# A hybrid decoder layer on eight cores: order of splits and products in the tail, whole loads of the first two x blocks

**Profile.** How to read it: one execution, slowest core, us unless ns; L and a number is a source line. 1 busy time by engine, 2 the same in 40 slices (tenths; PEclk the granted TensorE clock), 3 DMA queues, 4 the chain that set the end, 5 groups by cost and what they waited for, 6 DMA issues and landing times.

```text
span 228.7 us, 3744 instructions; the slowest of 8 cores (226.2 to 228.7 us)
## 1 busy us (share of the span) xinstructions
PE 209.7 (92%) x1422; PEld 175.5 (77%) x1422; DVE 187.6 (82%) x446; ACT 86.2 (38%) x134; POOL 1.8 (1%) x8
## 2 busy tenths in 40 slices
PE   8289999999999999999899999999999998985970
PEld 8168888888999999543446999999998886865860
DVE  0378989999995199999999998265899977999945
ACT  2367542740189510211010100104449664984330
POOL 1000000001000000000000000000000000000000
PEclk9958999999999999999999999999999999999998
DMA  5999499499999999999688989999999999960002
GB/s 78 258 334 317 107 280 329 132 248 307 279 307 351 380 308 261 302 261 287 234 236 265 272 271 298 295 340 258 355 325 342 334 333 309 327 241 0 1 0 92
DMA packets 16866, 58.63 MB, mean 256 GB/s; under 512 B 2000, under 2 KB 2128, under 8 KB 16848
## 3 DMA queue, kind: packets, MB, share of 16 engines
q1 hardware_dynamic: 16704, 58.34, 81.9%
q10 hardware_dynamic: 144, 0.05, 0.4%
HBM read 57.86 MB, written 0.52 MB: 255 GB/s over the span
## 4 chain that ended last, share of the span: by engine, by line
PE 70%; DVE 20%; DMA 4%; issue 2%; ACT 1%; SPq 0%; DVEq 0%; ACTq 0%
PE banks L1258 24%; PE banks L1230 11%; PE banks L1232 11%; PE banks L1231 11%; PE banks L1270 5%; DMA raw<-in_x_blocks 4%; DVE ring_lo L675 4%; DVE tree L675 4%; PE banks L1339 3%; DVE rot L675 2%; PE banks L1323 2%; DVE rot L1007 1%; PE banks L1314 1%; DVE tree L927 1%; DVE v_all L675 1%
## 5 line engine op out<-in xcount | busy, mean ns | idle before, releaser
L1258 PEld LDWEIGHTS banks<-hx,raw 128*128 128x128 f32 x576 | 65.0, 191 | 1.1 <-issue 0.9
L1258 PE MATMUL banks<-hx,raw 128*128 128x128 f32 (+1 forms) x576 | 65.7, 275 | 0.0
L675 DVE TENSOR_TENSOR ring_lo<-raw,ring_hi 128x1024 fp32r<-128x1024 f32 (+1 forms) x40 | 45.4, 1166 | 6.4 <-ACT ring_hi L480 6.0
L480 ACT ACTIVATE ring_hi<-raw 128x1024 fp32r<-128x1024 f32 (+1 forms) x40 | 38.7, 1009 | 17.5 <-DMA raw<-in_x_blocks 9.1
L1230 PE MATMUL banks<-wu_hi,ring_hi 128*128 128x512 f32 x64 | 26.2, 410 | 5.1 <-DVE wu_lo L681 4.5
L1270 PE MATMUL banks<-raw,hx 128*128 128x512 f32 x64 | 28.3, 597 | 0.0
L1232 PE MATMUL banks<-wu_hi,ring_lo 128*128 128x512 f32 x64 | 26.1, 408 | 0.0
L1231 PE MATMUL banks<-wu_lo,ring_hi 128*128 128x512 f32 x64 | 26.0, 407 | 0.0
L1270 PEld LDWEIGHTS banks<-raw,hx 128*128 128x128 f32 x64 | 11.9, 190 | 14.3 <-issue 14.1
L1230 PEld LDWEIGHTS banks<-wu_hi,ring_hi 128*128 128x128 f32 x64 | 12.7, 198 | 8.6 <-issue 4.7
L527 ACT ACTIVATE gelu_part<-gelu_part 128x128 f32<-128x128 f32 x4 | 1.2, 310 | 39.0 <-DVE gelu_part L1058 39.0
(11 more groups left out here) (177 smaller groups left out, 324.3 us busy)
## 6 DMA issues: line engine op xcount, KB each, us to landing
raw<-in_w_units SPq DMA_DIRECT2D x88, 512.0 KB, 9.0
rows_x<-in_x_rows SPq DMA_DIRECT2D x8, 512.0 KB, 7.8
raw<-in_x_blocks SPq DMA_DIRECT2D x6, 512.0 KB, 12.0
raw<-in_x_blocks SPq DMA_DIRECT2D x4, 256.0 KB, 10.4
hx<-in_x_ext SPq DMA_DIRECT2D x1, 520.0 KB, 9.5
b_c<-in_b_blk SPq DMA_DIRECT2D x1, 512.0 KB, 12.4
post_row<-in_post_norm SPq DMA_DIRECT2D x1, 512.0 KB, 7.4
ple_row<-in_ple_norm SPq DMA_DIRECT2D x1, 512.0 KB, 8.6
```

The lines of the kernel that those rows point to most:

```text
L480: S.activation(hi[:, cols], slot(u)[:, cols], ACT.Copy).then_inc(hi_done, 1)
L675: return V.tensor_tensor(o, a, b, op)
L1258: last = M.matmul(o[:, cols], w[:, at_k:at_k + P], moving(k), start=(k == 0), stop=(k == k_count - 1))
```

**Old kernel.**

| What | Value |
| --- | --- |
| Time before, median of 3 runs | 231.51 us (230.97 to 231.73) |
| The profiled execution | 230.51 us, span 228.7 us |
| TensorE matmul (PE) busy | 209.7 us, 92% of the span |
| VectorE (DVE) busy | 187.6 us, 82% |
| ScalarE (ACT) busy | 86.2 us, 38% |
| DMA | 58.63 MB, mean 256 GB/s |
| Chain that ended last | PE 70%, DVE 20%, DMA 4%, issue 2%, ACT 1% |
| Spans of the eight cores | 226.2 to 228.7 us |

**Computes.**

```python
h = rms_norm(x, pre_norm)
u_ssm, g_ssm, xc, bc, cc, g_conv, r_ssm, r_conv = split(h @ w_in)
y = s5_ssm(u_ssm, ...)                     # diagonal scan: 32 groups, 64 complex states each
y = gelu(y)
y = y * sigmoid(y @ w_glu + b_glu) * silu(g_ssm)
y_a = y @ w_ssm_out
z = bc * causal_dwconv(cc * xc, conv_w) * silu(g_conv)
y_b = z @ w_conv_out
merged = sigmoid(r_ssm) * y_a + sigmoid(r_conv) * y_b
o = merged @ w_o
x = x + rms_norm(o, post_norm)
e = (p @ w_ple) * sigmoid(x @ w_ple_gate)
x = x + rms_norm(e, ple_norm)
```

**Change tried.** Four things move, and no arithmetic changes. Blocks 0 and 1 of `x` are each loaded by one transfer of 512 KB in place of two of 256 KB, and ScalarE waits for the whole block. The outputs of the last scan chunk stand behind the first unit of `xc` in TensorE's list, in place of behind the fourth unit of that loop. `merged_lo(0)` and `merged_lo(1)` stand one split later in VectorE's list. `normed_product(0)` stands behind the `ple` splits; the split of `gate` (0, 0) follows it, that of `gate` (0, 1) follows the residual, and the rest follows `transposed_lo`. On ScalarE `transposed_hi` stands one unit of `gate` earlier.

```diff
-        first_half = [sem(f"first_half{i}") for i in range(len(HALVED))]
...
-        def wait_piece(engine, piece):
-            u, j = piece
-            if u in HALVED and j == 0:
-                engine.wait_ge(first_half[HALVED.index(u)], 16)
-            else:
-                wait_raw(engine, u)
-
...
-            def second_halves():
-
-                for u in HALVED:
-                    n = raw_index[u]
-                    sp.dma_start(slot(u)[:, half_cols(1)], x_blocks[u[1]][:, half_cols(1)]).then_inc(raw_full[n % RAW], 16)
-
             for u in UNITS:
-                if u in HALVED:
-                    sp.dma_start(slot(u)[:, half_cols(0)],
-                                 x_blocks[u[1]][:, half_cols(0)]).then_inc(first_half[HALVED.index(u)], 16)
-                    continue
-                if u == ("wu", 2):
-                    second_halves()
...
-                    wait_piece(act, piece)
+                    wait_raw(act, u)
...
             square_o(0)
             square_o(1)
-            hi_tail("gate", 1, 1)
+            hi_tail("gate", 1, 0)
             transposed_hi(0)
             transposed_hi(1)
             hi_tail("gate", 1, 3)
...
             lo_tail("co", 1, 3)
             merge_ssm(0)
-            lo_tail("so", 1, 1)
+            lo_tail("wo", 0, 0)
             merged_lo(0)
-            lo_tail("wo", 0, 0)
             merge_conv(1)
             lo_tail("wo", 1, 0)
             merge_ssm(1)
-            lo_tail("wo", 0, 1)
+            lo_tail("wo", 1, 1)
             merged_lo(1)
-            lo_tail("gate", 0, 1)
+            lo_tail("ple", 1, 0)
             dve.wait_ge(rows_loaded, 48)
...
             normed_product(0)
             first_half(osq_done, ssq_o)
+            lo_tail("gate", 0, 0)
             dve.wait_ge(osq_done, 2)
             run(inverse_rms(rstd_o[:], ssq_o[:, 0:1], va[:, 0:1], vb[:, 0:1], ssq_o[:, 1:2]), second_product())
             residual(0)
             residual(1)
             dve.wait_ge(x1_ready, 2)
-            lo_tail("gate", 0, 2)
+            lo_tail("gate", 0, 1)
             transposed_lo(0)
             transposed_lo(1)
             lo_tail("gate", 1, 3)
...
             for pair in range(KD // 2):
-                if pair == 1:
-                    outputs(3)
                 for name in ("xc", "cc"):
                     for i in range(2):
                         channel_unit((name, 2 * pair + i), own_and_halo, KD, TX)
+                        if (name, pair, i) == ("xc", 0, 0):
+                            outputs(3)
```

**Forecast.** The prediction took VectorE to bind in the tail and the landing of x1 to set the start. It summed 231.5 - 1.2 (tail) + 0.8 (whole loads) = 231.1 us, range 229.8 to 232.5.

**Effect.** Faster: a run takes 0.7% less time than it did.

The changed kernel took 229.87 us in the median of 13 runs (lowest 229.15), the kernel before 231.49 us in 13 runs beside it: ratio 0.993, 95% interval 0.9908 to 0.9952, so about 1.6 us less. In two of the 13 runs of the changed kernel the cores of one die were granted a lower clock (down to 0.81) and the time was 258 us, which now and then happens to the kernel before as well (259.58 us in one run); the ratios leave such runs out.

A forecast was written before the change was run, and what follows sets the result against it.

The forecast's parts named there:

- its 1.2 us: VectorE's tail: normed product 2.4 us earlier, one split before the inverse RMS gives back 1.14 us; 1.2 us kept to the end.
- whole loads cost 0.8 us: Start: whole blocks put 512 KB more ahead of x1's landing, 1.8 us at 298 GB/s; 0.8 us taken, passed on in full.
- The other case that the prediction named: Start: if a packet of double size costs little more than a half one, whole loads cost almost nothing.
- The fear that the gate's splits: Tail: slow-side case in which the gate's splits lose half the tail's gain and whole loads cost over 1.8 us: 232.8 us.
- the early scan outputs stall nothing: Last scan chunk: outputs three units of about 1.8 us earlier come just behind the state, so TensorE neither stalls nor gains.

**Why the prediction was right in its direction and too small.**

The whole change took 1.6 us off (229.87 against 231.49 us, ratio 0.993). The prediction's likeliest time was 231.1 us, 0.4 us less; it gave "same" a chance of 0.44 and "faster" 0.36. The direction was right. It missed the time by 1.2 us: 0.8 us is a price that it put on the whole loads and that the runs do not show, and 0.4 us is what the tail gave beyond its 1.2 us. That the time lies inside the predicted range (229.8 to 232.5 us) was partly luck: it does so by 0.07 us, and the runs of the kernel differ by more.

- The main cause is the order of VectorE's list in the tail, where a "split" (the making of a weight unit's low part) can stand ahead of work that others wait for. With that part of the change alone the kernel took 228.76 us against 231.43 us (ratio 0.9883), and with only the normed product (VectorE's product of `o` with the norm's gain) moved ahead of the gate's splits the ratio was 0.9893. Before, nine splits of 1.14 us stood between VectorE's second read of the transposed merge (where it makes that tensor's low part) and that product, whose square on ScalarE was done about 2.5 us earlier; now six stand there. In the mean of the cores the product comes 2.60 us earlier (10.82 us behind that read, then 8.22), and the one gate split behind it gives 1.14 us back (3.09 us to the residual, then 4.24). The prediction had 2.4 and 1.14 us for these two, so this mechanism was right and 0.2 us too small. From that read to VectorE's last instruction the traces show 33.90 us and then 32.25 us: 1.65 us less, as much as the whole measured gain.
- The other 0.2 us of these 1.65 us the prediction left out: it is TensorE's clock. In the kernel before TensorE idles 2.34 to 2.38 us while it waits for x1, the sum with the residual, ahead of its transposes, and in one profile the granted clock fell 0.1 to 0.4 us after TensorE had resumed on four of the eight cores (0.81 in the mean of 9 us around it, 0.52 in the 3 us from 206 us on one of them; the lower level, 1.2 GHz, is 0.5). There the gate, the products that follow the transposes, took 0.6 us longer from its first operand to its first sigmoid, 7.1 us against 6.5. The new order also shortens that idle time, to 1.83 us, and one core of eight still had a slow gate, so that the mean stretch fell from 6.83 to 6.63 us. With the kernel before left as it was and five more filler matmuls in that gap (idle 1.23 us) no core had one, and the time fell by 0.35% (interval 0.06% to 0.64%), 0.8 us. That is more than the 0.3 us that the mean stretch at the gate lost; the time is that of the slowest core, where the loss can weigh more than in the mean, but this was not shown. The Trainium skill, page "TensorE: Matmul & The Clock Gate", section "What's actually happening", says that the clock has the two levels 1.2 and 2.4 GHz and that an idle array falls to the lower. The trace agrees with two levels, 0.5 and 1.0 of full speed, and shows that after an idle time of 2.3 to 2.5 us the clock fell on some cores and not on others.
- The step "whole loads cost 0.8 us" was wrong, and is the largest part of the miss. With whole loads alone the ratio was 0.9998 (0.9972 to 1.0024), and the first work on block x1 began at 9.46 us, not later than with halved loads (9.50 to 9.95 us in five profiles). The prediction took the rate of bytes at 13 to 18 us, 298 GB/s (301 on the slowest core), for the start. In the first 8 us the count of packets is what is nearly the same, 521 before and 544 with whole loads, and whole blocks have packets of 4 KB in place of 2 KB, so 1.53 MB came in place of 1.01 MB. The other case that the prediction named, that the whole blocks cost almost nothing, is the one that the runs show; why the packets come at this pace there is open. The Trainium skill, page "DMA: Bandwidth & Descriptors", section "Specifications", sets the size for full line rate at 512 B. In the first 8 us of this kernel the traces differ from that: with blocks loaded in rows of 2 KB fewer bytes came than with rows of 4 KB.
- The fear that the gate's splits, which now come later, would take back half of the tail's gain did not come true: on the cores whose clock stayed up the stretch from the gate's first operand to its first sigmoid is 6.5 us in both kernels.
- The step "the early scan outputs stall nothing" was nearly right. The state was ready in time, but those outputs also wait for VectorE's read of the chunk before, which the prediction did not look for: 0.13 us on every core.
- In the traces the two moves in the tail do not quite add up. From the second read of the merge to VectorE's last instruction the product's new place alone took 1.42 us off, the later reads of the merge alone 0.59 us, both 1.75 us. The later reads saved 0.78 us ahead of the product, and five cores had a slow gate after an idle time of 2.50 us. On top of the product's move they bring the product forward by a further 0.33 us only (8.55 us behind the read, then 8.22), because ScalarE makes eight high parts in 7.68 us ahead of the square that the product needs, and VectorE then waits for it. The times (ratios 0.9893, 0.9982 and 0.9883) are too wide to tell a sum from less than a sum.

Left open: the tail alone measured 0.9883 (0.9855 to 0.991) and the whole change 0.993 (0.9908 to 0.9952). With only the scan outputs put back the change measured 0.9904 (0.9872 to 0.9935). Of that difference 0.13 us is shown as the stall of the scan outputs; in the one profile of the whole change two cores also waited 0.5 and 0.9 us for a late low part between the co and so products, which happens on single cores of other kernels too. Whether the early outputs cause more of it was not separated from noise.

**What to carry to other kernels.**

Where an engine works through a fixed list, look for the operation whose result others wait for and count what stands ahead of it that nobody needs yet: here moving three of nine splits saved 1.5 us on VectorE. Then look at the gap that it shortens on another engine: here that gap had also cost TensorE its clock on some cores, and filling it without any move took 0.8 us off. After such a move read the new wait (here ScalarE's square), since a second move against the old wait can bring little (here the product came only 0.33 us earlier by it). And a price for bytes should be taken from the stretch where they move.

**What was not expected of the hardware.**

Each core runs the same program, yet the granted clock fell 0.1 to 1.3 us after the end of an idle time of 2.3 to 2.5 us on 14 of the 24 cores in three profiles, after one of 1.8 to 1.9 us on one core of 24 in three profiles, and after one of 1.2 us on none of 16 in two. In the first 8 us of the program a core moved, in the mean of a profile, 521 to 559 packets, whether the first two blocks were halved (1.01 to 1.12 MB, five profiles) or whole (1.52 to 1.54 MB, three profiles).
